# Layer-0 attention on TensorE: value products split into two 64-row halves around the next scores, and projection work moved to whole items at chosen steps

## The edit

`values` has two parts. Part 0 of step g comes before the scores of g + 2, part 1 behind them. Both use 64-row weights: rows 0 to 63 of the exponentials go to one bank of PO and rows 64 to 127 to the other at the same time; in part 1 the two halves of rows have changed banks, and a semaphore (`pv_half`) makes part 1 wait for the end of part 0. A bank of PO now holds one map for both query tiles (it held both maps of one query tile), and the copy of L911 follows that. A step of the prompt has 16 value matmuls in the place of 8 (12 in the place of 6 on the diagonal). The values of cached keys stay in their form and come wholly as part 1. The marks of the projections are raised or lowered to multiples of 8 and change only at stops: at a block's first step, then each second step, the last group of a block having up to three steps.

```diff
--- before.py
+++ after.py
@@ -118,6 +118,7 @@
         b = of[7, t // 2]
         ready[pos] = b["at"] + 7
     mark = dict(pmark)
+    cap = [np_] * head_at[7] + [np_ + 16 * sum(1 for pos in range(NT) if ready[pos] <= g) for g in range(head_at[7], count)]
     m = 0
     for g in range(head_at[7] + 13, count):
         can = 16 * sum(1 for pos in range(NT) if ready[pos] <= g)
@@ -125,6 +126,19 @@
         if pmark[g] >= np_:
             m = min(can, m + step, 240 - HELD)
         mark[g] = pmark[g] + m
+
+    stops, g = [], 0
+    while g < count:
+        stops.append(g)
+        left = next(x for x in range(g, count) if steps[x]["final"]) - g
+        g += left + 1 if left < 3 else 2
+    m = 8 * LEAD0
+    for k, g in enumerate(stops):
+        upto = stops[k + 1] if k + 1 < len(stops) else count
+        least = max(need.get(x, 0) for x in range(g, upto))
+        m = max(m, least, min(8 * ((mark[upto - 1] + (7 if steps[g]["first"] else 2)) // 8), cap[g]))
+        for x in range(g, upto):
+            mark[x] = m
     total = 8 * len(items)
     g = count
     while mark[g - 1] < total:
@@ -428,7 +442,7 @@
         qk_in = [dsig("qk_in%d" % i) for i in range(11)]
         kv_out = [dsig("kv_out%d" % i) for i in range(11)]
         ck_in, cv_in = dsig("ck_in"), dsig("cv_in")
-        score_done, exp_done, pv_done = sig("score_done"), sig("exp_done"), sig("pv_done")
+        score_done, exp_done, pv_done, pv_half = sig("score_done"), sig("exp_done"), sig("pv_done"), sig("pv_half")
         end_step, po_out, sums_out, brs_done, on_done = sig("end_step"), sig("po_out"), sig("sums_out"), sig("brs_done"), sig("on_done")
         o_in = [dsig("o_in%d" % i) for i in range(5)]
         wo_in = [dsig("wo_in%d" % i) for i in range(2)]
@@ -908,7 +922,8 @@
                 e.wait_ge(pv_done.sem, pv_done.at(b["at"] + 1))
                 if n:
                     e.wait_ge(sums_out.sem, sums_out.at(n))
-                e.tensor_copy(OC[:, 0:m, :], PO[:, 0:m, 0:258]).then_inc(*po_out.up())
+                e.tensor_copy(OC[:, 0:m, :].rearrange("p i (a c) -> p i a c", a=2),
+                              PO[:, :, 0:129 * m].rearrange("p a (i c) -> p i a c", c=129)).then_inc(*po_out.up())
                 e.wait_ge(po_out.sem, po_out.at(n + 1))
                 e.reciprocal(s8[:, 0:m], OC[:, 0:m, 129]).then_inc(*end_step.up())
                 e.tensor_scalar(of[:, 0:m, 128], OC[:, 0:m, 128], RT_EPS, 1.0, ALU.mult, ALU.mult)
@@ -1226,6 +1241,8 @@
                     later_squares(3 * NT + k, OPT1[k])
             mlp(1)
 
+
+        halves = np.cumsum([st["kind"] != "cache" for st in L0["steps"]]).tolist()
 
         def tensor_program(e):
             now = [0]
@@ -1304,37 +1321,47 @@
                                                qt[64 * a:64 * a + 64, c0:c0 + 32], start=True, stop=True)
                 ins.then_inc(*score_done.up())
 
-            def values(g):
+            turned = [0]
+
+            def values(g, part):
                 st = L0["steps"][g]
                 u, pt, vx = st["u"], PT[g % 3], VX[st["u"] % 2]
-                e.wait_ge(exp_done.sem, exp_done.at(g + 1))
-                if st["first"] and st["n"]:
-                    e.wait_ge(po_out.sem, po_out.at(st["n"]))
-                if st["kind"] == "keys":
-                    if st["final"]:
-                        e.wait_ge(v_done.sem, v_done.at(NT * u + 2 * st["j"] + 2))
-                    for i in range(2):
-                        for b in range(2):
-                            if st["diag"] and b > i:
-                                continue
-                            c = b * 256 + (i * 128 if not (st["diag"] and b) else 0)
-                            for a in range(2):
-                                ins = e.matmul(PO[:, i, a * 129:a * 129 + 129], pt[:, a, c:c + 128], vx[:, 2 * st["i"] + b, 1 - a:130 - a],
-                                               start=(st["first"] and b == 0 and a == 0), stop=(st["diag"] and b == i), skip_group_check=True)
-                elif st["kind"] == "new":
-                    e.wait_ge(v_done.sem, v_done.at(NT * u + 17))
-                    for a in range(2):
-                        ins = e.matmul(PO[:, 0, a * 129:a * 129 + 129], pt[:, a, 0:128], vx[:, 16, 1 - a:130 - a], start=(a == 0), stop=False, skip_group_check=True)
-                else:
+                split = st["kind"] in ("keys", "new")
+                if part == (0 if split else 1):
+                    e.wait_ge(exp_done.sem, exp_done.at(g + 1))
+                    if st["first"] and st["n"]:
+                        e.wait_ge(po_out.sem, po_out.at(st["n"]))
+                    if st["kind"] == "new" or st["kind"] == "keys" and st["final"]:
+                        e.wait_ge(v_done.sem, v_done.at(NT * u + (17 if st["kind"] == "new" else 2 * st["j"] + 2)))
+                if split:
+                    if part == 1:
+                        e.wait_ge(pv_half.sem, pv_half.at(halves[g]))
+                        turned[0] ^= 1
+                    if st["kind"] == "new":
+                        work = [(0, 0, 16, 0)]
+                    else:
+                        work = [(0, i, 2 * st["i"], i * 128) for i in range(2)]
+                        work += [(1, 1, 2 * st["i"] + 1, 256)] if st["diag"] else [(1, i, 2 * st["i"] + 1, 256 + i * 128) for i in range(2)]
+                    for b, i, kb, c in work:
+                        for half in range(2):
+                            a, rows = half ^ turned[0], slice(64 * half, 64 * half + 64)
+                            ins = e.matmul(PO[:, a, i * 129:i * 129 + 129], pt[rows, a, c:c + 128], vx[rows, kb, 1 - a:130 - a],
+                                           start=(st["first"] and part == 0 and b == 0 and i == 0), stop=(st["kind"] == "keys" and st["diag"] and b == i and part == 1),
+                                           skip_group_check=True)
+                    if part == 0:
+                        ins.then_inc(*pv_half.up())
+                    else:
+                        ins.then_inc(*pv_done.up())
+                elif part == 1:
                     if st["i"] == 0:
                         e.wait_ge(cv_in.sem, cv_in.at(4 * u + 4))
                     for b in range(8):
                         for a in range(2):
                             for x in range(2):
                                 s32 = 32 * (st["i"] + x)
-                                ins = e.matmul(PO[s32:s32 + 32, 0, a * 129:a * 129 + 129], pt[:, a, x * 256 + b * 32:x * 256 + b * 32 + 32],
+                                ins = e.matmul(PO[s32:s32 + 32, a, 0:129], pt[:, a, x * 256 + b * 32:x * 256 + b * 32 + 32],
                                                CV[:, st["i"] + x, b, 1 - a:130 - a], start=False, stop=(b == 7), skip_group_check=True)
-                ins.then_inc(*pv_done.up())
+                    ins.then_inc(*pv_done.up())
 
             def turn_first_rows(t):
                 if t == 0:
@@ -1358,10 +1385,12 @@
             scores(1)
             for g in range(L0["end"]):
                 fill0(g)
+                if g < L0["count"]:
+                    values(g, 0)
                 if g + 2 < L0["count"]:
                     scores(g + 2)
                 if g < L0["count"]:
-                    values(g)
+                    values(g, 1)
 
             def mlp(l):
                 def up(i):
```

## The program it belongs to

```python
def diff_weights(q, k, lam, mask):
    s = jnp.einsum("bqhcd,bkhcd->bhcqk", q, k).astype(jnp.float32) * (HEAD_DIM ** -0.5)
    if mask is not None:
        s = jnp.where(mask, s, NEG_INF)
    p = jax.nn.softmax(s, axis=-1)
    return p[:, :, 0] - lam * p[:, :, 1]
...
            hn = rmsnorm(h, g_attn[l])
            q, k, v = jnp.split(hn @ w_a_qkv[l], 3, axis=-1)
...
                o = diff_attn_prompt(q, k, v, lam)      # prompt: block-causal over all past chunks of 64
...
                o = diff_attn_full(q, k_all, v_all, lam)  # running streams: 1024 cached rows and 32 new
            o = rmsnorm(o, a_subln[l]) * (1.0 - lam0)
            h = h + o.reshape(nb, ns, D_MODEL) @ w_a_o[l]
        h = h + sq_relu_mlp(rmsnorm(h, g_mlp[l]), w_ff1[l], w_ff2[l])
```

## Where the time went without the edit

| | |
|---|---|
| three runs, us | 2002.58, 1996.37, 2052.6; median 2002.58 |
| profiled execution, time | 2000.09 us |
| its span, slowest core | 1997.8 us (cores 1978.7 to 1997.8) |
| granted TensorE clock of the cores | 0.977 to 0.985 |
| PE busy | 1847.9 us, 92% |
| PE weight loads busy | 951.3 us |
| DVE, ACT, POOL busy | 833.3, 775.8, 715.3 us |
| chain that ended last | PE 78%, DMA 6%, DVE 5%, issue 5% |

### Its profile

The page is one execution under the profiler, slowest core; times in us unless marked ns, Lnnn a source line. Parts: engine busy times, 40 slices in busy tenths (PEclk is TensorE's granted clock), DMA queues, the critical chain, the costliest instruction groups (busy, mean ns, idle before and its releaser), DMA issues.

```text
span 1997.8 us, 43061 instructions; the slowest of 8 cores (1978.7 to 1997.8 us)
## 1 busy us (share of the span) xinstructions
PE 1847.9 (92%) x14748; PEld 951.3 (48%) x14888; DVE 833.3 (42%) x1912; ACT 775.8 (39%) x1085; POOL 715.3 (36%) x1325
## 2 busy tenths in 40 slices
PE   4799999899889999999999988889889999999997
PEld 2455555555444444444444455545434444444443
DVE  4776676666554111211134335546463121211134
ACT  5566665556453112111233335666543111121232
POOL 6755565555325223233343011111024323243342
PEclk9999999999999999999999999999799999999999
DMA  9868887864666406252273464555453303022012
GB/s 251 122 104 110 126 118 109 117 121 88 122 102 118 85 1 92 35 78 49 33 108 61 80 104 82 85 97 98 127 114 64 69 1 79 6 43 43 1 74 105
DMA packets 224947, 171.01 MB, mean 86 GB/s; under 512 B 156672, under 2 KB 198816, under 8 KB 222496
## 3 DMA queue, kind: packets, MB, share of 16 engines
q0 software_dynamic: 21984, 82.19, 26.4%
q1 hardware_dynamic: 200304, 77.15, 19.8%
q10 hardware_dynamic: 2448, 8.91, 1.4%
HBM read 176.42 MB, written 38.30 MB: 107 GB/s over the span
## 4 chain that ended last, share of the span: by engine, by line
PE 78%; DMA 6%; DVE 5%; issue 5%; POOL 2%; ACT 1%; SPq 1%; DVEq 0%; POOLq 0%; ACTq 0%
PE ps L1406 23%; PE pf L1388 12%; PE po L1388 12%; PE pf L1248 6%; PE po L1322 6%; PE ps L1285 3%; PE pf L1462 2%; PE pf L1455 2%; PE pf L1451 2%; PE ps L1499 2%; PE po L1533 2%; PE pf L1256 2%; DMA B<-on 2%; PE po L1430 1%; PE pf L1430 1%
## 5 line engine op out<-in xcount | busy, mean ns | idle before, releaser
L1003 DVE TENSOR_TENSOR h<-ps,h 128x1024 f32<-128x1024 f32 x136 | 166.6, 1225 | 728.5 <-PE ps L1406 728.5
L1151 ACT ACTIVATE pt<-ps 128x1024 bf16<-128x1024 f32 (+2 forms) x312 | 300.1, 964 | 199.8 <-PE ps L1285 132.7
L1170 ACT ACTIVATE rl<-po 128x512 f32<-128x512 f32 (+1 forms) x160 | 84.9, 533 | 490.3 <-PE po L1388 483.9
L747 POOL TENSOR_TENSOR h1a<-rl 128x512 bf16<-128x512 f32 (+1 forms) x160 | 147.1, 921 | 252.6 <-ACT rl L1170 250.9
L747 POOL TENSOR_TENSOR h1b<-rl 128x512 bf16<-128x512 f32 (+1 forms) x160 | 145.3, 912 | 253.1 <-ACT rl L1170 252.2
L1248 PE MATMUL pf<-wqkv,A 128*128 128x384 bf16 x1088 | 232.0, 332 | 1.9 <-DMA wqkv<-w_a_qkv 1.9
L1322 PE MATMUL po<-vx,pt 128*128 128x129 bf16 x2176 | 177.2, 224 | 28.3 <-DVE oc L911 27.1
L1217 ACT ACTIVATE pt<-ps 128x768 bf16<-128x768 f32 (+2 forms) x184 | 154.3, 866 | 93.1 <-DVE ps L1036 42.7
L1322 PEld LDWEIGHTS po<-vx,pt 128*128 128x128 bf16 x2176 | 128.0, 99 | 81.3 <-issue 75.8
L1170 ACT ACTIVATE rl<-pf 128x512 f32<-128x512 f32 (+1 forms) x160 | 85.4, 534 | 153.5 <-PE pf L1388 137.5
L1107 ACT ACTIVATE jk<-h 128x1024 bf16<-128x1024 f32 x68 | 72.0, 1058 | 156.3 <-DVE h L1003 92.8
(11 more groups left out here) (141 smaller groups left out, 2552.6 us busy)
## 6 DMA issues: line engine op xcount, KB each, us to landing
akv<-kv SPq DMA_DIRECT2D x136, 128.0 KB, 4.3
y<-ys SPq DMA_DIRECT2D x17, 512.0 KB, 2.6
cv<-cavx POOLq DMA_DIRECT2D x32, 260.0 KB, 7.6
ck<-cakt POOLq DMA_DIRECT2D x32, 256.0 KB, 6.6
w1b<-w_ff POOLq DMA_DIRECT2D x4, 2048.0 KB, 13.4
w2b<-w_ff POOLq DMA_DIRECT2D x4, 2048.0 KB, 14.2
h<-x ACTq DMA_DIRECT2D x13, 512.0 KB, 14.5
wqkv<-w_a_qkv POOLq DMA_DIRECT2D x16, 384.0 KB, 8.0
```

The lines of the kernel that those rows point to most:

```text
L747: e.tensor_tensor(H1[l][i % 2][:, fc, 0:n], RL[fc % 2][:, 0:n], RL[fc % 2][:, 0:n], ALU.mult).then_inc(*h1_done[l].up())
L1003: e.tensor_tensor(h[:, t, :], PS[k % 2][:].rearrange("p a n -> p (a n)"), h[:, t, :], ALU.add).then_inc(*hadd_done[l].up())
L1151: e.activation(out=PT[g % 3][:, :, 0:n], in_=PS[g % 2][:, :, 0:n], func=AF.Exp, scale=0.125).then_inc(*exp_done.up())
L1170: e.activation(out=RL[fc % 2][:, 0:n], in_=ring4(k)[:, 0:n], func=AF.Relu).then_inc(*relu_done[l].up())
```

## Timing with the edit

The edit cost 1.9% of the run time.

The changed kernel takes 2042.45 us (median; 2032.66 to 2047.54), the kernel before 2002.58 beside it: ratio 1.019, 95% interval 1.0157 to 1.0223. It is about 40 us slower, where 1976 us, 27 us less than before, was forecast. Some executions of every kernel are longer, with the cores of one die at a lower clock; this and every later time is the median of the others.

What follows compares the result with a forecast made beforehand. Layer-0 attention was taken as bound by TensorE. Terms -35 (mode changes), -8 (PO copy), +10 (exp), +8 (part 1's wait) gave -25, so 2003 to 1978, taken as 1976 us for possibly faster value matmuls; range 1948 to 2004.

Steps and rivals of the forecast that it cites:

- Fewer mode changes: Layer-0 attention: roughly 320 changes between 128-row and 64-row weights go, at about 0.11 us each: -35 us.
- Twice the value matmuls at no cost: Layer-0 values: twice as many matmuls should cost no time, as pairs in different banks run side by side.
- half-row pairs that don't overlap: Layer-0 values: 2176 further matmuls at 54 ns add 118 us, about 2095 us; slower by over 2% had chance 0.10.
- The second half's wait for the first half of the values: Layer-0 values: part 1 waits for part 0 across scores of only 0.21 us; +0.03 us in 288 steps, +8 us.
- Waits for the exp: Third step of groups without projections: some 0.85 us for a 0.96 us exp and signals; about 0.3 us in 32 groups, +10.
- The wait of a block's first values for VectorE's copy of the block before out of PSUM (PO): Block starts: 25 us of waits shrink by about 8, since a whole item (1.3 us) lies at every block's first step.

## Review

### Why the prediction was wrong

The change was forecast to take 2003 us to about 1976; it took it to 2042. The main cause is that the split of the values pays for the changes of weight mode that it saves with waits. It removes the mode change from scores to values (0.11 us a step), and puts the second half's wait for the first half of the values' products in the same place (0.09 to 0.11 us a step). In a step with projections the other mode change remains, and a new one comes behind the values. In a step without projections both are gone, but there the wait and the exp (0.96 us) take the time back: such a full step took 0.93 us with the old values and the projections moved, and 0.93 us in the changed kernel. With the split alone, projections where they were, the kernel took 2046.21 us (ratio 1.0218); with the wait taken out of that (and half of the products left out) 2014.58 us, 31 us less. The moved projections alone took 2014.63 us (1.0066). Gaps over 1 us come on top (23 us more), more than half of them where the trace points to late instructions.

- **Fewer mode changes, forecast -35 us: about right in size, but not all of it was worth anything.** The count was off: projections were forecast at 144 chosen steps, and only 105 steps have any, as at the others no whole item is due. Before, the ways from projections to scores and from scores to values held 0.11 us each beyond the columns, in 289 and about 277 steps: 31 + 31 us. After, the ways from projections to values (27.6 us for 90, 14.4 of them the projection's own columns) and from values to projections (0.10 us more than before in 98) hold 13 + 10 us. That is 38 to 39 us less. By "TensorEngine Tiling (Array Packing)", section "Key Properties", of the Trainium skill, a change of tiling mode, and not just of the tile, drains TensorE. The trace agrees, with 0.12 us beyond the columns between values and projections and none between scores and values where the first half's products were already done (0.22 us for 0.21 us of columns).
- **Twice the value matmuls at no cost: right.** Eight 64-row matmuls of 129 columns take 0.23 us, sixteen 0.45; before, eight took 0.47. The strongest way to slower that was named, half-row pairs that don't overlap (2095 us), didn't occur. The kernel became slower by ways that the sum held as small terms or not at all.
- **The second half's wait for the first half of the values, forecast 0.03 us a step and 8 us: the step that failed most.** It is 0.09 us in 280 steps, 24 us. The scores between the halves last 0.21 us. I took the first half's latency, about 0.2 us, as nearly covered by them, and left out the signal behind it and its way back to the queue: from the start of the first half's last matmul to the start of the second half the traces show 0.37 us, of which that matmul and the scores cover about 0.27. The exchange of PSUM banks that comes with the wait costs nothing: where 0.37 us had passed anyway, the second half followed the scores at once. Alone this turns 25 us of forecast gain into 9. Taking the wait out of the changed kernel brought about 13 us, since the exp took back most of the rest.
- **Waits for the exp, forecast 0.3 us in each of 32 steps (the third of a group without projections), 10 us: more than twice as much.** 108 steps, not 32, are the third or a later one since the last projections. The way from the second half of one step's values to the first half of the next is 28.1 us in 188 steps, of which 0.035 us each is columns: 21.5 us of waiting, and 3.9 us more are in gaps over 1 us. With exps of half the length the 28.1 us fell to 10.6. Steps without projections are 0.65 us of columns and the exp is 0.96 us; a group of three doesn't have the slack, and a group of two often not. With the old values and the projections moved, such a step took 0.93 us on average with its two mode changes, no more than in the changed kernel, so their removal was worth nothing there.
- **The wait of a block's first values for VectorE's copy of the block before out of PSUM (PO), forecast to shrink by 8 us because a whole item of projections would lie at every block's first step: it didn't shrink.** The gaps over 1 us that end with this copy went from 29.7 to 32.1 us, and to 36.3 with the projections alone moved. 4 of the 72 blocks begin without projections, and waits there make 5.1 of the 32.1 us. At others an item didn't cover the copy: after 1.4 us of projections the values still waited 0.88 us (at 505.28 us in the changed kernel), as VectorE had begun the copy only 1.5 us behind the block's last values, after 1.6 us of waiting for GpSimd and 0.6 us of work on an older block. All gaps over 1 us between groups grew by 10.4 us: 2.4 from the copy, 3.9 from the exp, and most of the rest where the profile shows nothing that was waited for.
- **Not in the sum: instruction fetch and the clock.** The changed kernel has 2,190 matmul and 2,192 weight-load records more, and PE's instruction queue moves 144 packets in the place of 125. Gaps inside a group of matmuls that end 1.2 to 1.7 us behind the landing of such a packet cost 15.3 us per core, 2.2 before. With the split alone, which has the same number of packets, they cost 6.4 us, so it takes the bunching too. "Runtime: NRT & Kernel Launch", section "Instruction fetch mechanics", of the Trainium skill says that instructions come in blocks of 16 KiB while the engine works on the present ones, and that this is mostly hidden. The trace shows the blocks (packets of 16,384 bytes); where the DMA engines are full it isn't hidden, with up to 6 us in one gap. The time at 1.2 GHz rose from 25.6 to 44.8 us a core, at most 10 us of lost work. It rose to 43.1 with the moved projections alone and stayed at 27.3 with the split alone; it goes with the bunched projections and their longer gaps.

The account by the trace, per core: mode changes -38, wait for the first half +24, exp +21, gaps over 1 us between groups +10 and inside them +12. That is +29 of the +42 us measured; the other 13 lie in short waits between values and scores and in values, scores and projections that ran at the lower clock, and I can't part these. No single repair suffices: with the wait gone and the exp halved the kernel took 2016.13 us, still about 14 more than before. The price of instruction fetch by itself stays open, as no kernel was run that took only that away.

### What to carry to other kernels

Here a change of weight mode and a wait for TensorE's own earlier result cost the same 0.1 us, with 0.21 us of other work between. Before an ordering removes the one by means of the other, write down the time between the producer's last matmul and the consumer, and count latency, signal and queue (0.37 us here). Removing a mode change in a step that then waits for another engine gains nothing: price savings only in steps whose next wait is already over. Count the groups from the finished plan, and not from the rule that makes it (105 steps with projections here, not 144). When work is bunched, look at the shortest step that is left against the other engines' time for a step (here 0.65 against 0.96 us), not at the mean.

### What the runs showed of the hardware

- A PE semaphore wait on its own matmul: the waiting matmul starts 0.37 us after the start of the last awaited one. With 0.21 us of other matmuls between, about 0.1 us of waiting remains; where 0.37 us had passed anyway, none.
- Pairs of 64-row matmuls of 129 columns with their own 128-column weights run at 0.028 us a matmul, nearly the full rate of two side by side at 2.4 GHz (0.027).
- Instruction fetch is to be seen on PE in such a dense stretch: gaps of 1 to 6 us in the middle of a group, ending 1.2 to 1.7 us after a 16 KB packet of its queue landed, with the DMA engines full just before; in one case the packet itself took 4.35 us.
